# First pass's rows picked with the one-hot table as the stationary operand, then transposed

**Trace summary.** One profiled execution on the slowest core, in us unless ns is written; L12 is line 12 of the kernel. 1 busy time (PEld: TensorE's weight loads), 2 busy tenths in 40 slices (PEclk: granted clock), 3 DMA queues, 4 the chain that ended last, 5 costly groups with the idle time before them and its releaser, 6 DMA issues.

```text
span 890.7 us, 13881 instructions
## 1 busy us (share of the span) xinstructions
PE 823.4 (92%) x5909; PEld 565.4 (63%) x5909; DVE 252.6 (28%) x700; ACT 137.0 (15%) x336; POOL 97.2 (11%) x142
## 2 busy tenths in 40 slices
PE   6999999999999999999979899999997999999930
PEld 5888878888888888877666567773433354344320
DVE  2173224000000000254585821363111021112108
ACT  0010113000000111132136641120000010000000
POOL 4300300000000000031203400020111001110030
PEclk9999999999999999999988979969998999999975
DMA  9799623637320348992205625937999999999931
GB/s 299 275 375 364 221 83 94 189 115 234 117 79 1 100 148 251 169 261 54 95 28 183 262 124 211 391 157 280 380 410 395 409 393 395 409 395 397 366 106 72
DMA packets 106552, 206.82 MB, mean 232 GB/s; under 512 B 23470, under 2 KB 60698, under 8 KB 105476
## 3 DMA queue, kind: packets, MB, share of 16 engines
q1 hardware_dynamic: 93492, 166.68, 53.1%
q0 software_dynamic: 9376, 32.80, 10.6%
q10 hardware_dynamic: 3632, 6.59, 2.1%
HBM read 192.97 MB, written 13.08 MB: 231 GB/s over the span
## 4 chain that ended last, share of the span: by engine, by line
PE 85%; DVE 7%; DMA 4%; issue 2%; ACT 1%; SPq 1%; POOL 0%; POOLq 0%; DVEq 0%; ACTq 0%
PE ps L652 44%; PE ps L1225 16%; PE ps L1214 8%; DMA slot<-moe_w 2%; PE ps L703 2%; PE ps L1182 1%; PE ps L1039 1%; PE ps L982 1%; PE ps L1055 1%; PE ps L990 1%; PE ps L1008 1%; PE ps L1207 1%; PE ps L865 1%; DVE fin L1867 1%; DMA scr<-r_rows,rowk 1%
## 5 line engine op out<-in xcount | busy, mean ns | idle before, releaser
L1225 PE MATMUL ps<-slot,hT 128*32 128x512 f32 x1408 | 157.3, 606 | 6.0 <-DMA slot<-moe_w 4.7
L652 PE MATMUL ps<-rw,slot 128*128 128x264 f32 x640 | 142.6, 385 | 0.0
L652 PEld LDWEIGHTS ps<-rw,slot 128*128 128x128 f32 x640 | 120.8, 189 | 21.7
L652 PE MATMUL ps<-xw,slot 128*128 128x264 f32 x512 | 120.3, 391 | 0.8 <-issue 0.8
L1225 PEld LDWEIGHTS ps<-slot,hT 128*32 128x32 f32 x1408 | 46.2, 112 | 112.3 <-issue 108.2
L652 PEld LDWEIGHTS ps<-xw,slot 128*128 128x128 f32 x512 | 96.8, 192 | 19.4 <-issue 2.3
L1214 PE MATMUL ps<-slot,hT 128*32 128x256 f32 x1408 | 79.1, 380 | 0.7 <-DMA slot<-moe_w 0.7
L652 PE MATMUL ps<-hT,slot 128*128 128x264 f32 x352 | 79.8, 386 | 0.0
L652 PEld LDWEIGHTS ps<-hT,slot 128*128 128x128 f32 x352 | 66.3, 190 | 10.9
L1214 PEld LDWEIGHTS ps<-slot,hT 128*32 128x32 f32 x1408 | 44.2, 110 | 30.8 <-DMA slot<-moe_w 1.2
L652 PE MATMUL ps<-yT,slot 128*128 128x264 f32 x256 | 59.4, 388 | 0.5 <-ACT yT L1428 0.5
(11 more groups left out here) (416 smaller groups left out, 804.2 us busy)
## 6 DMA issues: line engine op xcount, KB each, us to landing
slot<-moe_w SPq DMA_DIRECT2D x64, 1024.0 KB, 18.5
slot<-moe_w SPq DMA_DIRECT2D x16, 2048.0 KB, 22.5
slot<-ffn_w SPq DMA_DIRECT2D x22, 1024.0 KB, 8.5
slot<-ffn_w SPq DMA_DIRECT2D x8, 1408.0 KB, 6.6
slot<-w_in_even SPq DMA_DIRECT2D x4, 2048.0 KB, 13.6
r_rows<-silu ACTq DMA_DIRECT2D x1, 6144.0 KB, 32.0
slot<-w_out_even SPq DMA_DIRECT2D x2, 2048.0 KB, 23.2
slot<-w_in_odd SPq DMA_DIRECT2D x2, 2048.0 KB, 12.3
```

Source lines behind the costliest of these rows:

```text
L652: mm = pe.matmul(out, lhs(k), rhs(k), start=(k == 0), stop=(k == n - 1))
L1225: mm = pe.matmul(ps[t][32 * j:32 * j + 32, :].rearrange("p (w n) -> p w n", w=2), xgT[:, cap * k + 32 * t:cap * k + 32 * t + 32], moe_slab ...
```

**Old kernel.**

- median of 3 runs: 889.21 us
- the profiled execution's own time: 892.3 us
- its span: 890.7 us
- mean granted TensorE clock: 0.955
- TensorE matmul busy: 823.4 us (92%)
- TensorE weight load busy: 565.4 us (63%)
- VectorE busy: 252.6 us (28%)
- ScalarE busy: 137.0 us (15%)
- GpSimd busy: 97.2 us (11%)

**Reference program.**

```python
x = deepnorm(x, attention(x) @ w_out_odd, ln1_g, ln1_b)      # layer_norm(ALPHA*x + f)
logits = x @ wr + br
top_val, top_idx = lax.top_k(logits, 2)
gates = softmax(top_val)
for e in range(8):                                          # w1, w3, w2: 1024 x 1024 each, float32
    h = silu(x @ w1[e]) * (x @ w3[e])
    y += (combine[..., e:e+1] * h) @ w2[e]
x = deepnorm(x, y, ln2_g, ln2_b)
```

**Modification.** The picking product is turned round. Before, a block of 128 channels of `xrow` was the stationary operand and `sel` (96 places) streamed past it, 8 blocks by 3 token tiles, which gives channels on partitions. After, 32 places of `sel` are stationary on each of four column strips, and each strip streams another quarter (256 channels) of `xrow`, for 3 groups of places by 3 token tiles. ScalarE copies the result to `hmid`, TensorE transposes it in 128x128 blocks, and VectorE applies scale and shift from there. The first pass may start when four of the eight channel blocks are written; the list of experts is worked out after `xgT` and no longer ahead of it.

```diff
@@ -1175,14 +1175,20 @@
             keep_busy(2)
             pe.wait_ge(sel_ready, 1)
             pe.wait_ge(xhat_done, 3)
-            for a in range(2):
-                for c in range(4):
-                    for t in range(3):
-                        m = P if t < 2 else 8
-                        mm = pe.matmul(ps[(3, 7)[a]][:, CAP * c:CAP * c + CAP],
-                                       xrow[0:m, t, P * (4 * a + c):P * (4 * a + c) + P], sel[0:m, t, :],
+            for u in range(3):
+                for t in range(3):
+                    m = P if t < 2 else 8
+                    for j in range(4):
+                        mm = pe.matmul(ps[(3, 3, 7)[u]][32 * j:32 * j + 32, 256 * (u % 2):256 * (u % 2) + 256],
+                                       sel[0:m, t, 32 * u:32 * u + 32], xrow[0:m, t, 256 * j:256 * j + 256],
                                        start=(t == 0), stop=(t == 2))
-                mm.then_inc(xq_t, 1)
+                if u:
+                    mm.then_inc(sel_done, 1)
+            for u in range(3):
+                pe.wait_ge(sel_copied, (1, 1, 2)[u])
+                for half in range(2):
+                    mm = pe.transpose(ps[4 + half][:, P * u:P * u + P], hmid[:, u, P * half:P * half + P], ident)
+            mm.then_inc(xq_t, 2)
             pe.wait_ge(passes_ready, 1)
             n = pe.value_load(npass[0:1, 0:1], min_val=NE, max_val=MAXP)
 
@@ -1216,8 +1222,11 @@
                                        moe_slab(4 + m // 4)[:, m % 4, 256 * j:256 * j + 256], start=(m == 0), stop=(m == KD - 1))
                     return mm
 
-                pe.wait_ge(xq_copied, 2 * i + 2)
+                first = isinstance(i, int) and i == 0
+                pe.wait_ge(xq_copied, 1 if first else 2 * i + 2)
                 for k in range(KD):
+                    if first and k == KD // 2:
+                        pe.wait_ge(xq_copied, 2)
                     if k % 2 == 0:
                         arrived(k // 2, 32)
                     for t in range(nt):
@@ -1487,6 +1496,10 @@
                 m = P if t < 2 else 8
                 act.activation(xrow[0:m, t, :], xrow[0:m, t, :], ACT.Identity, scale=tscale[0:m, t:t + 1],
                                bias=nbias[0:m, t:t + 1]).then_inc(xhat_done, 1)
+            for a in range(2):
+                act.wait_ge(sel_done, a + 1)
+                act.copy(hmid[:, 2 * a:(2, 3)[a], :].rearrange("p u n -> p (u n)"),
+                         ps[(3, 7)[a]][:, 0:(512, 256)[a]]).then_inc(sel_copied, 1)
             act.wait_ge(route_in, 1)
             act.activation(gate[:, 1, :], gate[:, 0, :], ACT.Exp).then_inc(gate_e, 1)
             act.wait_ge(passes_ready, 1)
@@ -2043,6 +2056,24 @@
                 ins = V.tensor_copy(rowk[:, :, k], rowf[:, k, :])
             ins.then_inc(rowk_ready, 1)
 
+            def rows_by_channel(banks, base, cap):
+                for a in range(2):
+                    dve.wait_ge(xq_t, base + a + 1)
+                    for c in range(4 * a, 4 * a + 4):
+                        ins = V.tensor_scalar(xgT[:, cap * c:cap * c + cap], ps[banks[a]][:, cap * (c % 4):cap * (c % 4) + cap],
+                                              vec[:, V_LN1G + 8 + c:V_LN1G + 9 + c], vec[:, V_LN1B + 8 + c:V_LN1B + 9 + c],
+                                              ALU.mult, ALU.add)
+                    ins.then_inc(xq_copied, 1)
+
+            dve.wait_ge(xq_t, 2)
+            for c in range(KD):
+                ins = V.tensor_scalar(xgT[:, CAP * c:CAP * c + CAP].rearrange("p (u s) -> p u s", u=3),
+                                      ps[4 + c % 2][:, 0:3 * P].rearrange("p (u j s) -> p j u s", u=3, j=4)[:, c // 2],
+                                      vec[:, V_LN1G + 8 + c:V_LN1G + 9 + c], vec[:, V_LN1B + 8 + c:V_LN1B + 9 + c],
+                                      ALU.mult, ALU.add)
+                if c % 4 == 3:
+                    ins.then_inc(xq_copied, 1)
+
             link(V.scalar_tensor_tensor(out=late[0:1], in0=wide32[0:1], scalar=-1.0 / (WIDE - CAP), in1=rank[0:1],
                                         op0=ALU.mult, op1=ALU.add))
             link(V.scalar_tensor_tensor(out=late[0:1], in0=sixth[0:1], scalar=1.0 / WIDE, in1=late[0:1],
...
-            rows_by_channel((3, 7), 0, CAP)
             dve.wait_ge(gate_e, 1)
```

More of the change, by code:

```diff
@@ L282, in build @@
         chosen, counted, passes_ready = sem("chosen"), sem("counted"), sem("passes_ready")
-        sel_ready, sel_done, cur_ready = sem("sel_ready"), sem("sel_done"), sem("cur_ready")
+        sel_ready, sel_done, sel_copied = sem("sel_ready"), sem("sel_done"), sem("sel_copied")
         xg_in, rowk_ready, gb_in = sem("xg_in"), sem("rowk_ready"), sem("gb_in")
```

**Effect.** Change in run time: -0.4%.

| | before | after |
|---|---|---|
| median of 20 runs | 888.38 us | 886.09 us |
| ratio after to before, 95% interval | | 0.996 [0.9948, 0.9971] |
| the profiled execution's own time | 892.3 us | 885.64 us |
| its span | 890.7 us | 884.1 us |
| mean granted TensorE clock | 0.955 | 0.965 |

By the ratio the kernel is 0.4% faster, about 3.6 us of 888.38 (interval 2.6 to 4.6); the two medians themselves differ by only 2.3 us. Two of the 20 runs after were slow ones of 1101.33 and 1442.22 us, at a mean granted clock of 0.742 and 0.557, and the ratio leaves them out. The two profiled executions differ by 6.7 us, more than either; the trace of before is of an execution 3.9 us above its median, so the spans of this pair overstate the gain.

What follows compares the result with a forecast made beforehand. TensorE's chain was taken to bound the kernel: 6.5 us gained at full clock, less 1.7 for half clock, moves the start 4.8 us; with perhaps 1 us from the first pass, about 5.7 reaches the end: 883.5 us, range 879.5 to 887.5.

Steps and rivals of the forecast that it cites:

- The path bounds the kernel there; the pick is slow through full weight loads and half clock: From 585.21 us TensorE is the chain; its 13.18 us pick is slow through full 128x128 weight loads and clock 0.51.
- The sum: Pick to first pass: 8.0 us against 14.5 at full clock, a gain of 6.5 us; about 14 us at half clock.
- The 4.3 us of picking at full clock: New pick's 72 matmul instructions, sized from the down projection's 32 in 1.9 us: 4.3 us, or 8.6 at half clock.
- The term of the transposes: Twelve transpose instructions after the new pick, sized from four in 0.7 us: about 2.0 us, or 4.0 at half clock.
- The 0.4 us of uncovered copy: Between new pick and first pass, an estimated 0.4 us of copy not hidden behind other work.
- Almost no gain at half clock: With the clock at half, new pick to first pass takes about 14 us against the old 14.5 us.
- The clock falls at 586 us again and comes back after some 3.5 us, because the new streams are dense: TensorE's clock in the new pick: some 3.5 us at half, a loss of 1.7 us from the full-clock gain.
- the mixed case that the prediction took: New pick partly at half clock, some 3.5 us; the first pass's start then moves by about 4.8 us.
- The 1 us less that it guessed for the first pass: First pass loses perhaps 1 us less to its half-clock opening.
- The late list is off the path: List of experts is ready later, but its first use waits until the first pass frees a weight slot.
- Nearly all of the gain reaches the end: Later expert loads, triggered by TensorE's progress, shift with it, so about 5.7 us reaches the kernel's end.
- The rival, half clock through the whole first pass, near 904 us: Copies and transposes keep gate and up projections at half clock, 22.46 us becoming about 41; slower by over 1% got 0.04.

**Why the prediction was right in its range and wrong in some of its steps.**

The main cause of the outcome is the form of the pick. With the list of experts put back ahead of the scaling, the new pick alone gave 0.9961 of the time before (0.9945 to 0.9976), as much as the whole change (0.996); with the old pick and only the list moved, the ratio was 1.0 (0.9982 to 1.0018). The gain reaches the end through the stream of expert weights. In seven of eight traces (three of the kernel before, one of the changed one, four of variants), the start of the pick differing by 5.1 us and the first weight load, counted from it, by 8.2 us, the span ended 281.3 to 283.7 us after that load; the eighth, 290.7 us, is of a variant in which a late scatter of rows held TensorE. Holding the weight loads alone back, the first by 7.9 us, with TensorE's first pass unchanged, cost 5.2 us by medians.

The predicted 883.5 us (879.5 to 887.5, most likely within 1%) stands against 886.09 us: inside the range, a gain of 0.4% where 0.6% was forecast. That it fell inside is in part luck, as misses of opposite sign stand in it: the new path was dearer in the sum than it measured, and less of what it saves reached the timed runs. Step by step:

- *The path bounds the kernel there; the pick is slow through full weight loads and half clock.* It held. TensorE's weight loads were busy for 1.66 of each 2.00 us in the old pick at half clock, for 0.58 in the new one at the same clock. The old pick took 10.44 to 14.09 us in four traces, the new one 4.76 us at full clock and 8.69 at half. Weight loads of 128 columns took 192 ns at the median in the trace where the clock held for the first half of the old pick; those of 32 columns took 108 ns. The Trainium skill, page "TensorE: Matmul & The Clock Gate", section "LDWEIGHTS (loading the stationary operand)", says that a load's time goes by its columns and not by its rows. The traces agree on the rows (a load of 8 rows took 102 ns, one of 128 rows 109 ns); on columns they show less than proportion, 108 ns for a quarter of them and not 48.
- *The sum.* The 4.3 us of picking at full clock measured 4.7, and the 8.6 us at half clock 8.6. The term of the transposes was mis-sized: twelve instructions, 2.0 us, were counted, and there were six, 0.94 us. Each matmul of this program appears as two instructions (72 for the 36 of the new pick), each transpose as one (6 for 6). The 0.4 us of uncovered copy was 0. So pick to first pass was 7.0 us at full clock, not 8.0, and 11.5 at half, not 14. "Almost no gain at half clock" was wrong: the start moved 3.2 to 3.9 us even there.
- *The clock falls at 586 us again and comes back after some 3.5 us, because the new streams are dense.* This step failed, both ways. In three of four traces with the new pick the clock stayed at 1.00 through the pick and into the first pass; in the fourth it fell as the pick began and stayed at 0.50 through 8.7 us of picking, the transposes and 5.5 us of the first pass. With the old pick it fell in four of four traces, in one only after 5 us. What TensorE ran ahead of the pick was the same in all. So the new pick met the half clock less often in these traces, but is not proof against it; eight traces don't say how often. Against the old pick at half clock throughout, the first pass began 3.2 to 3.9 us sooner with the new pick at half clock and 7.6 to 8.4 us sooner at full clock, which brackets the mixed case that the prediction took. The 1 us less that it guessed for the first pass was 1.35 us less with the clock up (21.11 us for 22.46) and 1.05 us more with the clock down (23.51).
- *The late list is off the path.* It held in the traced execution, with 0.7 us to spare: VectorE wrote the list at 596.6 us, SyncE had read it by 597.6, and the instruction of TensorE that frees the slot ended at 598.3. The first load was late all the same; it went out at 601.23. SyncE waited for TensorE's signal that the slot is free, and the trace has that signal at 601.00, 2.7 us after the instruction that gives it. With the list worked out ahead of all else, this signal came within 0.1 us and the first load stood 12.7 us behind the pick's start, not 15.3, the first pass starting at the same place. But there the second slot's signal came 2.9 us late, its load went out 2.6 us later than in the changed kernel, counted from the pick, the scatter of rows was delayed too, and the kernel took 891.64 us. So no run shows that the place of the list costs anything, or that the 2.65 us can be had.
- *Nearly all of the gain reaches the end.* From the pick on, in the traced pair, it held: first pass 7.6 us sooner, first load 6.7, end 7.5. In the timed runs it is 3.6 us by the ratio and 2.3 by the medians. Three things of that gap are seen. The pick itself starts anywhere from 581.7 to 586.9 us, which is as large as the effect. The one execution traced first was above its median. And where the clock held for the first 5 us of the old pick, the first pass began 11.8 us after the pick's start and not 14.7 to 15.4, so that the new pick is only 4.7 us sooner at full clock and 0.3 us at half. How often the old pick is met so isn't on record, but the mean granted clock of most runs is: the three traces of before with the pick wholly at half clock are of executions at 0.954 to 0.955, the one with the clock up for 5 us is at 0.961. Of 29 timed runs of before, the seven at 0.955 or less have a median of 891.65 us and the seven at 0.960 or more one of 888.23; of the changed kernel, the thirteen at 0.960 or more have 886.04. The clock fell in other stages of every trace too, so how much of the missing 4 us or so is the clock in the pick stays open.
- *The rival, half clock through the whole first pass, near 904 us.* It did not occur: with the clock fallen in the pick the first pass took 23.51 us, not 41.

**What to carry to other kernels.**

Where a small product is bound by weight loads, try turning it so that the narrow table is the stationary operand on all column strips and the wide rows stream: here 13.3 to 14.1 us became 8.7 us at the same half clock, and six transposes with their copies gave back only 1.5. Ahead of a stage that a DMA stream fills, count to the issue of the first load and not to the first matmul, and look at which of its waits the issuing queue ends last: here not the list, but the signal that a slot is free. What is moved out of the way of one consumer can land in that stream: a scatter that started with the weights instead of ahead of them left TensorE waiting for 6.8 us.

**What was not expected of the hardware.**

With the same pick and the same work of TensorE ahead of it, the clock fell in some executions and not in others: it was 1.00 through the new pick in three traces and 0.50 in one; before the fall TensorE had done the same short matmuls and fillers each time.

In the changed kernel SyncE stood for 3.4 us between reading the list and its next instruction. It waited for TensorE's signal that a weight slot is free, and the trace has that signal 2.7 us after the end of the instruction that gives it (601.00 and 598.31 us). In each of the three traces in which the new pick ran at full clock, one of the first three such signals was late, by 2.7, 2.7 and 2.9 us; in the other five traces all three came within 0.1 us. These ends are modelled by the profile, but the other signals fit them. A fetch of instructions is a tempting cause. The Trainium skill, page "Runtime: NRT & Kernel Launch", section "Instruction fetch mechanics", says that engines refill their instructions in 16 KiB blocks through a DMA queue. A packet of 16,384 bytes, which fits that, moved on the instruction queue here, but it started at 600.71 us and took 1.2 us, so it ended after SyncE had gone on at 601.0. Where the delay comes from stays open.
